# A decoder trunk in split fp32r: the first chunks of four matrix products take the high tokens first and the low tokens last

## The chip, the cores and the metric

The kernel runs on one core of one Trainium2 chip. The metric is device microseconds of one execution; the time before is the median of three runs, 1712.74 us (1710.99 to 1715.1).

## The reference

264 tokens (256 of a prompt, 8 samples) go through two layers of width 1024. Each layer: normalisation, a mixer of two gated branches (short convolution and retention), whose result `m` goes through an output projection `w_o` and is added to x; normalisation and a SwiGLU channel mixer (layer 0 dense with 3584 hidden values, layer 1 the two best of eight experts); normalisation and a gate per layer input. Cut to what matters:

```python
def mixer(...):
    ...
    m = jax.nn.sigmoid(ga) * a + jax.nn.sigmoid(gr) * r
    return m @ w_o, new_buf, new_state

x = x + mix
hn = rms_norm(x, norm_ffn_g[i])
f = swiglu(hn, w_dense_gu[i // 2], w_dense_down[i // 2])   # layer 0; moe(hn, ...) in layer 1
x = x + f
gate = jax.nn.sigmoid(rms_norm(x, norm_ple_g[i]) @ w_ple_gate[i])
x = x + gate * (p[i] @ w_ple[i])
```

The outputs are the normalised trunk of both groups and the new states.

## The kernel before, in words

**Split products.** Weights and tokens are fp32. Each operand is split in a high part (rounded to fp32r by ScalarE) and a low part (the rest, by VectorE), and a product is three matmuls: high weight by high token, high weight by low token, low weight by high token (`three`, L2097). Tokens lie transposed, in eight tiles of 128 features by 264 tokens; the high and low tiles of x are `xht` and `xlt`, those of the mixer's result are parts of `frt`.

**Weights in chunks.** A chunk is 1 MB, mostly all eight k-tiles by 256 output columns, that is two output tiles of 24 matmuls each. SP loads chunks into six buffers `raw`, ScalarE casts each to `whi` (L979), VectorE makes `wlo` (L1510); there are three buffers of each. The casts stand in each engine's program at a fixed place, two chunks ahead (`AHEAD`). A buffer of `whi` comes free when PE has begun a later chunk (`chunk_begun`).

**Order.** Each engine has its own program, and the order in each is written out by hand; they meet at semaphores alone. `free(p)` (L2088) makes PE wait until the output tile that had the PSUM bank before is taken: three banks take turns (`RING`), but for tiles with banks of their own (`in_bank`, `FREE_AFTER`), to which the first two tiles of each output projection belong. The eight tiles of the projection stand directly ahead of those of the dense block, so the dense block's tiles 0, 1 and 2 lie in the banks of projection tiles 5, 6 and 7.

**Normalisation.** The matmuls run on tokens that are not yet divided by their root mean square; only the gain is in them. Squares and their sum over the tiles are made by GpSimd (`squares`, L576), or squares by ScalarE and sums by GpSimd (`sums`, L593). The matmul `stat` (L2243) sums them over the partitions into bank 3, ScalarE takes the root (`root`), VectorE sharpens it (`recip`, four operations), and VectorE multiplies each output tile with it when it takes it out of PSUM (`take`, L1540).

**The four places.**

- Output projection, both layers: ScalarE rounds m tile by tile (`m_round`, L1089), VectorE makes the rest (`m_rest`, L1697). `chunk_late` (L2122) runs the first chunk: six k-tiles of both output tiles, and then the last two; it waits for each low token tile. VectorE adds each output tile to x (L1726), ScalarE and VectorE make the high and low tokens for the next block (L985, L1520), with the weight casts in between.
- Dense block of layer 0, first chunk: `chunk` with a wait for each low token tile; `stat(1)` stands behind the third k-tile of its second output tile.
- Last gate (layer 1): the expert block ends with `scatter` (L1934), which brings expert rows back into token order in PSUM. VectorE adds each tile to x (L1488), and the low token of the tile before it follows directly; ScalarE rounds a tile and squares the one before. The banks of scatter tiles 5, 6 and 7 are those of tiles 0, 1 and 2, so these wait for the additions. The gate's first chunk runs k by k over both tiles with a wait for each low token. The second chunk does the high weights of its first tile, `stat(5)`, the high weights of its second tile and then the low weights. Chunks three and four follow, whose last two tiles wait for VectorE's second and third `take`.
- Behind it, VectorE runs a loop over eight tiles (`ple_dve`, L1188): take, product with the gate's other factor, addition to x; ScalarE the sigmoid, the gain and the squares of the final normalisation, GpSimd their sums.

Of the kernel before, what the change touches and what calls it, by code (L numbers as in the profile page):

```python
# [36 lines left out]
T = SEQ + NB  # L37
# [114 lines left out]
def program(nc, A, O):  # L152
# [4 lines left out]
    with es:  # L157
# [613 lines left out]
        def ple_act(act, cast, root, split_x, square, l, turns=0):  # L771
            b, t = CB[l], TB[l]
            last = l == DEPTH - 1
            norm = NORM_OF["ple", l]

            def sigmoid(j):

                act.wait_ge(tile_taken, t["pg"] + j + 1)
                nc.scalar.activation(pg_tile(l, j), pg_tile(l, j), ACT.Sigmoid).then_inc(psig, 1)

            def final_tile(j):

                act.wait_ge(*x_at(6, j))
                nc.scalar.activation(xg_tile(j), x[:, j, :], ACT.Copy,
                                     scale=vec[:, GAIN[6] + j:GAIN[6] + j + 1]).then_inc(xg_done, 1)
                square(6, j)

            if last:
                root(norm)
                cast(b["pg"] + 1 + AHEAD, turns)  # L790
                for j in range(KT):
                    sigmoid(j)
                    if j >= 2:
                        final_tile(j - 2)
                final_tile(6)
                final_tile(7)
                return
            for i in range(4):
                if i > 0:
                    sigmoid(2 * i - 1)  # L800
                if i < 3:
                    cast(b["pg"] + i + AHEAD, turns)
                if i > 0:
                    split_x(3, (2 * i - 2, 2 * i - 1))
                if 0 < i < 3:
                    square(3, 2 * i - 2)
                    square(3, 2 * i - 1)
                if i == 2:
                    cast(b["pg"] + 3 + AHEAD, turns)
                sigmoid(2 * i)  # L810
            square(3, 4)
            square(3, 5)
            sigmoid(7)
            split_x(3, (6, 7))
            square(3, 6)
            square(3, 7)
            cast(CB[1]["in"] + AHEAD)
# [8 lines left out]
        def moe_act(act, cast, root, split_x, square, take_pw):  # L826
# [125 lines left out]
            cast(b + 5 + AHEAD, last * 7 + 6)  # L952
            for j in range(KT):
                split_x(5, (j,))
                if j > 0:
                    square(5, j - 1)
            square(5, 7)
            cast(CB[1]["pg"] + AHEAD, n * (NE * MOE_TURNS))
            ple_act(act, cast, root, split_x, square, 1, n * (NE * MOE_TURNS))

# [227 lines left out]
        def ple_dve(dve, v, cast, recip, take, split_x, l, turns=0):  # L1188
# [16 lines left out]

            if last:
                cast(b["pg"] + AHEAD, turns)
                recip(NORM_OF["ple", l])
                mine(0)
                mine(1)  # L1210
                cast(b["pg"] + 1 + AHEAD, turns)
                for j in range(2, KT):
                    add(j - 2)
                    mine(j)
                add(6)
                add(7)
                dve.wait_ge(sq_ready, 7)
                dve.wait_ge(sqr_done, SQR[6] + 7)
                v.tensor_tensor(nwt[:, :], sacc[:, :], sq_tile(6, 6), ALU.add).then_inc(sum_done, 1)
                return  # L1220
# [21 lines left out]
        def moe_dve(dve, v, cast, recip, take, split_x, link, n_chain, newton):  # L1242
# [243 lines left out]
            for j in range(KT):  # L1486
                dve.wait_ge(scat_ready, j + 1)
                v.tensor_tensor(x[:, j, :], PS[:, LAST_BANK[j], 0:T], x[:, j, :], ALU.add).then_inc(moe_done, 1)  # L1488
                if j > 0:
                    split_x(40, 5, j - 1)  # L1490
            split_x(40, 5, 7)
            cast(b + 5 + AHEAD, last * 7 + 6)
            ple_dve(dve, v, cast, recip, take, split_x, 1, n * (NE * MOE_TURNS))

# [255 lines left out]
        def x_split(n8):  # L1750

            return xl_ready, [n8 + k + 1 for k in range(KT)]
# [12 lines left out]
                      each=(x_split({0: 16, 1: 40}[l]) if i == 0 else None))  # L1765


        def moe_pe(pe, ready, three, tiles_hi, tile_lo, stat):
            mm = nc.tensor.matmul
            b = CB[1]["ffn"]  # L1770

# [271 lines left out]
            scatter(range(4, 8))  # L2043

            t, turns = TB[1]["pg"], n * (NE * MOE_TURNS)
            ready(CB[1]["pg"], turns)
            wide = CB[1]["pg"] % CAST
            for k in range(KT):
                pe.wait_ge(xl_ready, 40 + k + 1)
                for i in range(2):  # L2050
                    at = 256 * k + 128 * i
                    ins = three(PS[:, bank_of(t + i), 0:T], whi[:, wide, at:at + 128], wlo[:, wide, at:at + 128],
                                xht[:, k, :], xlt[:, k, :], k == 0, k == 7, k == 0 and i == 0)
                    if k == 7:
                        ins.then_inc(tile_ready, 1)
            for i in range(1, 4):
                c = CB[1]["pg"] + i
                if i == 1:
                    pe.wait_ge(hi_done, RAW * turns + c + 1)
                    tiles_hi(c, t + 2, range(KT), (0,))  # L2060
                    stat(5)
                    tiles_hi(c, t + 2, range(KT), (1,))
                    ready(c, turns)
                    tile_lo(c, t + 2, 0)
                    tile_lo(c, t + 2, 1)
                    continue
                ready(c, turns)
                for h in range(2):
                    j = 2 * i + h
# [2 lines left out]
                    for k in range(KT):  # L2072
# [2 lines left out]
                                    wlo[:, c % CAST, at:at + 128], xht[:, k, :], xlt[:, k, :], k == 0, k == 7,  # L2075
                                    k == 0 and h == 0)
                    ins.then_inc(tile_ready, 1)


        @block.tensor  # L2080
        def _(pe):
# [37 lines left out]
                        if norm is not None and n == at_tile and k == (nk - 1 if at_k is None else at_k):  # L2119
                            stat(norm)  # L2120

            def chunk_late(c, p, each, norm, ah, al):  # L2122

                ready(c)
                outs = [free(p), free(p + 1)]

                def some(n, ks):

                    for k in ks:
                        if n == 0:  # L2130
                            pe.wait_ge(each[0], each[1][k])
                        at = k * 256 + n * 128
                        ins = three(outs[n], whi[:, c % CAST, at:at + 128], wlo[:, c % CAST, at:at + 128],
                                    ah[:, k, :], al[:, k, :], k == 0, k == 7, n == 0 and k == 0)
                    return ins

                some(0, range(6))
                some(1, range(6))
                some(0, (6, 7)).then_inc(tile_ready, 1)
                if norm is not None:  # L2140
                    stat(norm)
                some(1, (6, 7)).then_inc(tile_ready, 1)

            def two_late(c, p, each, norm):

# [109 lines left out]
            for l in range(DEPTH):  # L2255
# [90 lines left out]
                pe.wait_ge(r_lo, l + 1)  # L2346
                for i in range(2):
                    chunk(b["ret"] + i, t["ret"] + 4 * i, 4, 4, frt[:, 0:4, :], frt[:, 4:8, :])
                chunk_late(b["o"], t["o"], (m_lo, [8 * l + k + 1 for k in range(8)]), None, frt[:, 8:16, :], frt[:, 16:24, :])
                for i in range(1, 4):  # L2350
                    chunk(b["o"] + i, t["o"] + 2 * i, 8, 2, frt[:, 8:16, :], frt[:, 16:24, :])
                if l == 0:
                    for hf in range(2):
                        c0, t0 = b["ffn"] + 22 * hf, t[f"gu{hf}"]
                        if hf == 0:
                            chunk(c0, t0, 8, 2, xht, xlt, each=x_split(8), norm=1, at_tile=1, at_k=2)
                        else:
                            chunk(c0, t0, 8, 2, xht, xlt)
                        chunk(c0 + 1, t0 + 2, 8, 2, xht, xlt)
# [6 lines left out]
                    pw_pe(chunk, l)  # L2366
                    ple_pe(pe, chunk, stat, 0)
                else:
                    moe_pe(pe, ready, three, tiles_hi, tile_lo, stat)

            pe.wait_ge(ms_ready, 5)

# [72 lines left out]
```

## Time and profile before

| | us |
|---|---|
| median of 3 runs | 1712.74 |
| profiled execution | 1714.31 |
| its span | 1712.1 |
| PE busy | 1693.8 |
| VectorE (DVE) busy | 1385.3 |
| ScalarE (ACT) busy | 1083.3 |
| GpSimd (POOL) busy | 182.0 |

The span is the time from the first to the last instruction of the profiled execution. PE is the matmul engine, PEld its weight loads. A row of the timeline has the start in us, the duration in us, engine, line, operation, output and inputs, a count where rows were merged, and in brackets how long the engine had been idle before and what released it. Matmuls are pipelined, so one begins before the last has ended; what they cost is the distance from start to start.

### The profile page before, as it was taken

To read this page: it belongs to the slowest core of one execution; us is meant where nothing else is said; L and a number is where in the kernel's file an instruction comes from. 1 tells how busy PE (TensorE), PEld (TensorE's weight loads), DVE (VectorE), ACT (ScalarE), POOL (GpSimd) and SP (SyncE) were. 2 spreads that over 40 slices of the span, in tenths; PEclk is the share of its full clock that TensorE was granted. 3 is DMA by queue.
4 is the path that set the end of the run, shared out by engine and by line. 5 is a ranking of instruction groups with operands and counts; after the bars stand their busy time and mean duration, and the time that the engine had idled before them with its cause. 6 is when DMAs were issued, how large, how long until landed. Compare 5 with 4: busy or idle time off the path is not lost.

```text
span 1712.1 us, 27207 instructions
## 1 busy us (share of the span) xinstructions
PE 1693.8 (99%) x10326; PEld 1516.4 (89%) x10326; DVE 1385.3 (81%) x1252; ACT 1083.3 (63%) x920; POOL 182.0 (11%) x160
## 2 busy tenths in 40 slices
PE   9999999999999999999999999999999999999997
PEld 8999999999999999878888888888888888888887
DVE  6876766556587866798898989898988988888897
ACT  5345444344553454677777777777777777777766
POOL 1211400000221113420000000000000000000002
PEclk9999999999999999999999999999999999999999
DMA  9754555655565544599999999999999999999990
GB/s 341 238 179 154 173 176 160 206 171 156 190 223 173 184 167 160 186 356 387 373 395 391 356 394 381 370 393 369 372 392 371 378 391 353 393 382 355 381 367 26
DMA packets 281003, 494.91 MB, mean 289 GB/s; under 512 B 8224, under 2 KB 127264, under 8 KB 280928
## 3 DMA queue, kind: packets, MB, share of 16 engines
q1 hardware_dynamic: 274832, 473.03, 77.3%
q0 software_dynamic: 5936, 20.64, 3.9%
q8 instruction: 55, 0.90, 0.2%
q10 hardware_dynamic: 160, 0.17, 0.0%
q14 instruction: 20, 0.16, 0.0%
HBM read 481.58 MB, written 12.23 MB: 288 GB/s over the span
## 4 chain that ended last, share of the span: by engine, by line
PE 90%; DVE 5%; ACT 2%; DMA 1%; issue 1%; POOL 0%; SPq 0%; DVEq 0%; ACTq 0%; POOLq 0%
PE PS L1882 11%; PE PS L1886 11%; PE PS L1885 11%; PE PS L2099 11%; PE PS L2102 11%; PE PS L2103 11%; PE PS L1902 6%; PE PS L1906 6%; PE PS L1905 6%; DVE wlo L1510 3%; PE PS L1920 1%; ACT whi L979 1%; DMA raw<-in_w_exp_gu 1%; PE PS L2310 1%; DMA raw<-in_w_in 1%
## 5 line engine op out<-in xcount | busy, mean ns | idle before, releaser
L1510 DVE TENSOR_TENSOR wlo<-raw,whi 128x2048 fp32r<-128x2048 f32 x450 | 1038.6, 2312 | 221.6 <-ACT whi L979 216.6
L979 ACT ACTIVATE whi<-raw 128x2048 fp32r<-128x2048 f32 x449 | 860.3, 1918 | 361.5 <-PE PS L2099 161.5
L1882 PE MATMUL PS<-whi,xh 128*128 128x512 f32 x896 | 354.9, 396 | 1.9 <-DVE wlo L1510 1.4
L1886 PE MATMUL PS<-whi,xl 128*128 128x512 f32 x896 | 349.7, 390 | 0.0
L1885 PE MATMUL PS<-wlo,xh 128*128 128x512 f32 x896 | 349.0, 389 | 0.0
L2099 PE MATMUL PS<-xh,whi 128*128 128x264 f32 x1168 | 335.5, 287 | 0.4 <-DVE xl L1520 0.4
L2102 PE MATMUL PS<-xl,whi 128*128 128x264 f32 x1168 | 332.3, 285 | 0.0
L2103 PE MATMUL PS<-xh,wlo 128*128 128x264 f32 x1168 | 332.2, 284 | 0.0
L2099 PEld LDWEIGHTS PS<-xh,whi 128*128 128x128 f32 x1168 | 221.6, 190 | 1.3 <-DVE xl L1520 0.8
L2102 PEld LDWEIGHTS PS<-xl,whi 128*128 128x128 f32 x1168 | 221.6, 190 | 0.2
L2103 PEld LDWEIGHTS PS<-xh,wlo 128*128 128x128 f32 x1168 | 220.4, 189 | 0.0
L1882 PEld LDWEIGHTS PS<-whi,xh 128*128 128x128 f32 x896 | 168.3, 188 | 37.1 <-DVE wlo L1510 3.3
L1886 PEld LDWEIGHTS PS<-whi,xl 128*128 128x128 f32 x896 | 168.1, 188 | 36.1
L1885 PEld LDWEIGHTS PS<-wlo,xh 128*128 128x128 f32 x896 | 168.5, 188 | 33.2
L1902 PE MATMUL PS<-whi,fr 128*128 128x512 f32 x448 | 175.4, 392 | 0.1
L1906 PE MATMUL PS<-whi,fr 128*128 128x512 f32 x448 | 174.5, 389 | 0.0
L1905 PE MATMUL PS<-wlo,fr 128*128 128x512 f32 x448 | 174.3, 389 | 0.0
L2099 PE MATMUL PS<-fr,whi 128*128 128x264 f32 x480 | 137.4, 286 | 1.2 <-DVE fr L1697 1.2
L2103 PE MATMUL PS<-fr,wlo 128*128 128x264 f32 x480 | 136.3, 284 | 0.0
L2102 PE MATMUL PS<-fr,whi 128*128 128x264 f32 x480 | 135.9, 283 | 0.0
L1902 PEld LDWEIGHTS PS<-whi,fr 128*128 128x128 f32 x448 | 84.1, 188 | 17.9 <-DVE wlo L1510 0.9
L1906 PEld LDWEIGHTS PS<-whi,fr 128*128 128x128 f32 x448 | 84.1, 188 | 17.7
(297 smaller groups left out, 1639.7 us busy)
## 6 DMA issues: line engine op xcount, KB each, us to landing
raw<-in_w_exp_gu SPq DMA_DIRECT2D x224, 1024.0 KB, 7.5
raw<-in_w_exp_down SPq DMA_DIRECT2D x112, 1024.0 KB, 7.0
raw<-in_w_in SPq DMA_DIRECT2D x43, 1024.0 KB, 5.1
raw<-in_w_dense_gu SPq DMA_DIRECT2D x28, 1024.0 KB, 5.0
raw<-in_w_dense_down SPq DMA_DIRECT2D x16, 896.0 KB, 5.0
raw<-in_w_o SPq DMA_DIRECT2D x8, 1024.0 KB, 5.0
raw<-in_w_ple_gate SPq DMA_DIRECT2D x8, 1024.0 KB, 6.4
scr<-in_state_tiles POOLq DMA_DIRECT2D x8, 512.0 KB, 3.9
```

Source lines behind the costliest of these rows:

```text
L979: nc.scalar.activation(whi[:, c % CAST, :], raw[:, c % RAW, :], ACT.Copy).then_inc(hi_done, 1)
L1510: v.tensor_tensor(wlo[:, c % CAST, :], raw[:, c % RAW, :], whi[:, c % CAST, :].bitcast(F32), ALU.subtract).then_inc(lo_done, 1)
L1882: ins = mm(PS[:, bank, :], gh[:, 128 * kk:128 * kk + 128], wh, start=kk == 0, stop=False)
L1885: mm(PS[:, bank, :], gh[:, 128 * kk:128 * kk + 128], wl, start=False, stop=False)
L1886: ins = mm(PS[:, bank, :], gl[:, 128 * kk:128 * kk + 128], wh, start=False, stop=kk == 7)
L1902: ins = mm(PS[:, h, :], ah, wh, start=first and kk == 0, stop=False)
L1905: mm(PS[:, h, :], ah, wl, start=False, stop=False)
L1906: ins = mm(PS[:, h, :], al, wh, start=False, stop=last and kk == 3)
L1920: ins = nc.tensor.transpose(PS[:, 4, 128 * k:128 * k + 128], aam[:, 128 * k:128 * k + 128], ident)
L2099: ins = mm(out, wh, ah, start=first, stop=False)
L2102: mm(out, wh, al, start=False, stop=False)
L2103: return mm(out, wl, ah, start=False, stop=last)
```

## The change

The output projections of both layers and the first chunk of the dense block go through a new helper `chunk_split`: it waits for the weights and for both output tiles' banks, runs for each k both weight parts on the high tokens of both tiles (`high_parts`, waits for the high tokens alone), and then the high weights on the low tokens, tile by tile (`low_parts`). `stat(1)` stands between the two low parts. In the last gate the first chunk's high parts are followed by the second chunk's high weights on the high tokens, then the low parts of both, then the second chunk's low weights; `stat(5)` moves behind the first tile of the third chunk. VectorE does all eight additions ahead of the eight low tokens, ScalarE all eight roundings ahead of the eight squares, and both cast the gate's last chunk ahead of root and `recip`. The number of matmuls is the same.

```diff
@@ ple_act (ScalarE), last gate
             if last:
+                cast(b["pg"] + 1 + AHEAD, turns)
                 root(norm)
-                cast(b["pg"] + 1 + AHEAD, turns)
@@ moe_act (ScalarE)
             for j in range(KT):
                 split_x(5, (j,))
-                if j > 0:
-                    square(5, j - 1)
-            square(5, 7)
+            for j in range(KT):
+                square(5, j)
@@ ple_dve (VectorE), last gate
                 cast(b["pg"] + AHEAD, turns)
+                cast(b["pg"] + 1 + AHEAD, turns)
                 recip(NORM_OF["ple", l])
                 mine(0)
                 mine(1)
-                cast(b["pg"] + 1 + AHEAD, turns)
@@ moe_dve (VectorE)
                 v.tensor_tensor(x[:, j, :], PS[:, LAST_BANK[j], 0:T], x[:, j, :], ALU.add).then_inc(moe_done, 1)
-                if j > 0:
-                    split_x(40, 5, j - 1)
-            split_x(40, 5, 7)
+            for j in range(KT):
+                split_x(40, 5, j)
@@ moe_pe (PE), last gate
+            high_parts(c, t, xht, (xh_ready, 40))
+            pe.wait_ge(hi_done, RAW * turns + c + 2)
             for k in range(KT):
...
+                for h in range(2):
+                    at = 256 * k + 128 * h
+                    ins = mm(PS[:, bank_of(t + 2 + h), 0:T], whi[:, (c + 1) % CAST, at:at + 128], xht[:, k, :],
+                             start=k == 0, stop=False)
+            low_parts(c, t, xlt, (xl_ready, 40))
+            for h in range(2):
+                for k in range(KT):
+                    at = 256 * k + 128 * h
+                    ins = mm(PS[:, bank_of(t + 2 + h), 0:T], whi[:, (c + 1) % CAST, at:at + 128], xlt[:, k, :],
+                             start=False, stop=False)
+                    if h == 0 and k == 0:
+                        ins.then_inc(chunk_begun, 1)
+            ready(c + 1, turns)
+            tile_lo(c + 1, t + 2, 0)
+            tile_lo(c + 1, t + 2, 1)
+            for i in range(2, 4):
                 c = CB[1]["pg"] + i
-                if i == 1:
-                    pe.wait_ge(hi_done, RAW * turns + c + 1)
-                    tiles_hi(c, t + 2, range(KT), (0,))
-                    stat(5)
-                    tiles_hi(c, t + 2, range(KT), (1,))
...
                     ins.then_inc(tile_ready, 1)
+                    if j == 4:
+                        stat(5)
@@ helpers (PE); chunk_late goes
+            def high_parts(c, p, ah, high):
+
+                for k in range(KT):
+                    pe.wait_ge(high[0], high[1] + k + 1)
+                    for n in range(2):
+                        at = 256 * k + 128 * n
+                        ins = mm(PS[:, in_bank(p + n), 0:T], whi[:, c % CAST, at:at + 128], ah[:, k, :],
+                                 start=k == 0, stop=False)
+                        if k == 0 and n == 0:
+                            ins.then_inc(chunk_begun, 1)
+                        mm(PS[:, in_bank(p + n), 0:T], wlo[:, c % CAST, at:at + 128], ah[:, k, :],
+                           start=False, stop=False)
+
+            def low_parts(c, p, al, low, norm=None):
+
+                for n in range(2):
+                    for k in range(KT):
+                        pe.wait_ge(low[0], low[1] + k + 1)
+                        at = 256 * k + 128 * n
+                        ins = mm(PS[:, in_bank(p + n), 0:T], whi[:, c % CAST, at:at + 128], al[:, k, :],
+                                 start=False, stop=k == KT - 1)
+                    ins.then_inc(tile_ready, 1)
+                    if norm is not None and n == 0:
+                        stat(norm)
+
+            def chunk_split(c, p, ah, al, high, low, norm=None):
+
                 ready(c)
+                for n in range(2):
+                    free(p + n)
+                high_parts(c, p, ah, high)
+                low_parts(c, p, al, low, norm)
@@ main loop (PE)
-                chunk_late(b["o"], t["o"], (m_lo, [8 * l + k + 1 for k in range(8)]), None, frt[:, 8:16, :], frt[:, 16:24, :])
+                chunk_split(b["o"], t["o"], frt[:, 8:16, :], frt[:, 16:24, :], (m_hi, 8 * l), (m_lo, 8 * l))
...
                         if hf == 0:
-                            chunk(c0, t0, 8, 2, xht, xlt, each=x_split(8), norm=1, at_tile=1, at_k=2)
+                            chunk_split(c0, t0, xht, xlt, (xh_ready, 8), (xl_ready, 8), 1)
```

## Rows read from the trace of the kernel before

**Rows 1.** The page: busy time by engine, and the chain that ended last by engine.
```profile
PE 1693.8 (99%) x10326; PEld 1516.4 (89%) x10326; DVE 1385.3 (81%) x1252; ACT 1083.3 (63%) x920; POOL 182.0 (11%) x160
...
PE 90%; DVE 5%; ACT 2%; DMA 1%; issue 1%; POOL 0%; SPq 0%; DVEq 0%; ACTq 0%; POOLq 0%
```

**Rows 2.** Waits of PE: total us, times, longest.
```profile
PE PS L2099 <- DVE fr L1697: 1.2, 4, 0.3
...
PE PS L2099 <- DVE xl L1520: 0.4, 2, 0.3
```

**Rows 3.** Timeline of PE at the first chunk of layer 0's output projection.
```profile
190.91 0.29 PE L2099 MATMUL PS<-fr,whi 128*128 128x264 f32 x1
...
192.65 0.39 PE L2099 MATMUL PS<-fr,whi 128*128 128x264 f32 x1 [0.27 <-DVE fr L1697]
...
193.12 0.29 PE L2099 MATMUL PS<-fr,whi 128*128 128x264 f32 x1
```

**Rows 4.** Timeline of ACT and of DVE, same place.
```profile
193.23 0.42 ACT L1089 ACTIVATE fr<-z 128x264 fp32r<-128x264 f32 x1 [0.47 <-POOL z L675]
...
195.50 2.29 DVE L1510 TENSOR_TENSOR wlo<-raw,whi 128x2048 fp32r<-128x2048 f32 x1 [1.38 <-ACT whi L979]
```

**Rows 5.** Timeline of PE at the dense block's first chunk, up to the second's start.
```profile
214.15 0.29 PE L2099 MATMUL PS<-xh,whi 128*128 128x264 f32 x1
...
217.53 0.39 PE L2099 MATMUL PS<-xh,whi 128*128 128x264 f32 x1 [0.26 <-DVE xl L1520]
...
219.09 0.61 PE L2248 MATMUL PS<-sacc,con 128*128 128x264 f32 x2
...
221.38 0.28 PE L2099 MATMUL PS<-xh,whi 128*128 128x264 f32 x1
```

**Rows 6.** Timeline of DVE and of ACT, same place.
```profile
215.02 0.89 DVE L1726 TENSOR_TENSOR x<-PS,x 128x264 f32<-128x264 f32 x2
...
222.73 0.78 DVE L1543 TENSOR_TENSOR z<-PS,rstd 128x264 f32<-128x264 f32 x2
...
215.47 0.99 ACT L985 ACTIVATE xh<-x,small 128x264 fp32r<-128x264 f32 x2 [3.21 <-DVE x L1726]
```

**Rows 7.** Timeline of PE and of DVE behind layer 1's output projection.
```profile
694.12 1.11 PE L1790 MATMUL PS<-idr,xl 128*88 128x128 f32 x12
...
693.76 0.89 DVE L1726 TENSOR_TENSOR x<-PS,x 128x264 f32<-128x264 f32 x2
```

**Rows 8.** Timeline of PE at the last gate.
```profile
1674.97 0.39 PE L1940 MATMUL PS<-pl,xh 128*128 128x264 f32 x1 [1.10 <-DVE x L1488]
...
1675.35 0.36 PE L2099 MATMUL PS<-xh,whi 128*128 128x264 f32 x1
...
1684.03 0.71 PE L2248 MATMUL PS<-sacc,con 128*128 128x264 f32 x2 [0.41 <-POOL sacc L601]
```

**Rows 9.** Timeline of DVE at the last gate.
```profile
1672.54 0.76 DVE L1488 TENSOR_TENSOR x<-PS,x 128x264 f32<-128x264 f32 x2
...
1686.05 0.42 DVE L1535 TENSOR_SCALAR nwt<-PS 128x264 f32<-128x264 f32 x1
...
1687.91 0.77 DVE L1543 TENSOR_TENSOR z<-PS,rstd 128x264 f32<-128x264 f32 x2
...
1691.72 0.43 DVE L1543 TENSOR_TENSOR z<-PS,rstd 128x264 f32<-128x264 f32 x1
...
1693.00 0.43 DVE L1543 TENSOR_TENSOR z<-PS,rstd 128x264 f32<-128x264 f32 x1
...
1700.35 0.43 DVE L1543 TENSOR_TENSOR z<-PS,rstd 128x264 f32<-128x264 f32 x1 [1.10 <-PE PS L2103]
```

**Rows 10.** Timeline of ACT at the last gate.
```profile
1673.54 0.91 ACT L985 ACTIVATE xh<-x,small 128x264 fp32r<-128x264 f32 x2
...
1684.78 0.48 ACT L999 ACTIVATE sq_root<-PS,epsb 128x264 f32<-128x264 f32 x1 [1.35 <-PE PS L2248]
```

**Rows 11.** GpSimd's sums at the last gate, by line: duration ns min/median/max.
```profile
L601 POOL TENSOR_TENSOR sacc<-sacc,pg__51 x6: 825/830/2675, 1676.8 to 1681.3; 128x264 f32<-128x264 f32 x6
```

More of the change, by code:

```diff
@@ L1765, in ple_pe, with moe_pe @@
                       each=(x_split({0: 16, 1: 40}[l]) if i == 0 else None))
-        def moe_pe(pe, ready, three, tiles_hi, tile_lo, stat):
+        def moe_pe(pe, ready, three, high_parts, low_parts, tile_lo, stat):
             mm = nc.tensor.matmul
@@ L2045, in moe_pe @@
             t, turns = TB[1]["pg"], n * (NE * MOE_TURNS)
-            ready(CB[1]["pg"], turns)
-            wide = CB[1]["pg"] % CAST
+            c = CB[1]["pg"]
+            ready(c, turns)
+            high_parts(c, t, xht, (xh_ready, 40))
+            pe.wait_ge(hi_done, RAW * turns + c + 2)
             for k in range(KT):
[L2049 to L2056, printed above, removed]
-                c = CB[1]["pg"] + i
-                if i == 1:
-                    pe.wait_ge(hi_done, RAW * turns + c + 1)
-                    tiles_hi(c, t + 2, range(KT), (0,))
-                    stat(5)
-                    tiles_hi(c, t + 2, range(KT), (1,))
[L2063 to L2066, printed above, removed]
+                for h in range(2):
[14 more added lines that the diff above has]
+            for i in range(2, 4):
+                c = CB[1]["pg"] + i
                 ready(c, turns)
@@ L2120, in chunk @@
                             stat(norm)
-            def chunk_late(c, p, each, norm, ah, al):
-                ready(c)
[L2125 to L2142, printed above, removed]
+            def high_parts(c, p, ah, high):
[20 more added lines that the diff above has]
+            def chunk_split(c, p, ah, al, high, low, norm=None):
+                ready(c)
+                for n in range(2):
+                    free(p + n)
+                high_parts(c, p, ah, high)
+                low_parts(c, p, al, low, norm)
             def two_late(c, p, each, norm):
@@ L2368, in _ @@
                 else:
-                    moe_pe(pe, ready, three, tiles_hi, tile_lo, stat)
+                    moe_pe(pe, ready, three, high_parts, low_parts, tile_lo, stat)
             pe.wait_ge(ms_ready, 5)
```

## The prediction

> **What bounds the kernel now.** I read the page first: its table of busy times and its chain of waits. TensorE (PE) is busy for 1693.8 of the 1712.1 us, and 90% of the chain that ended last is PE work [rows 1]. No matmul is added or removed here, so only PE's idle time, about 18 us, can change, and the tail behind its last matmul. The list of waits of PE says how little of that lies at the edited chunks: two waits in each output projection and two in the dense block, under 2 us in all by its figures [rows 2]. I then opened the timeline of PE at each edited chunk, since what a wait costs there is the distance between matmul starts, restart included. The unit is the spacing of the 128x264 matmuls: 174 of them lie between 193.12 and 214.15 us, 0.121 us each [rows 3, 5].
>
> **Output projection, layer 0.** Before: the triples k=3, 4, 5 of tile 0 take from 190.91 to 193.12, where nine matmuls unhindered take 1.09; so 1.12 us are lost, waiting for the low tokens 4 and 5 [rows 3]. After: the high parts wait for ScalarE's rounding alone. The chunk starts nine matmuls ahead of 190.91, at 189.82, and comes to k=7 after 28 of them, at 193.21. The rounding of tile 7 ends at 193.23+0.42=193.65 [rows 4], so PE goes on at 193.70: 0.49 lost, and 0.11 for the restart (the first matmul behind a wait lasts 0.39 instead of 0.28 [rows 3]). Lost after: 0.60, saved: 0.52 us. The low tokens are there by 194.12 (VectorE has been idle since then, 1.38 us ahead of its cast at 195.50 [rows 4]), before the low parts begin at 194.3. VectorE's next additions stand behind that cast, which waits for ScalarE, so they come no earlier.
>
> **Dense block, first chunk.** Before: it starts at 214.15, waits twice for low tokens, the second time until 217.53, and the next chunk starts at 221.38 [rows 5]. From 217.53 these are 27 matmuls (3.27), the restart (0.11) and the statistics matmul, which is left with 3.85-3.38=0.47. The high/low order takes both waits away: high token 7 is rounded at 215.47+0.99=216.46 [rows 6], before PE would need it. But the new helper asks for both PSUM tiles before its first matmul, where the old one asked for the second only behind 24 matmuls. The dense block's second tile lies in the bank of output tile 6 (three banks in turn, eight output tiles ahead), which is free when VectorE has added tile 6 to x. That addition is the first of the two from 215.02 on, 0.43 long: 215.45 [rows 6]. It follows a chain of weight casts between ScalarE and VectorE that the projection's 0.52 us doesn't move. PE, in program order, could be there at 214.15-0.52=213.63 and stands until 215.51, with all behind it. Then restart 0.11, 48 matmuls 5.81, statistics 0.47: 221.90 for the start of the next chunk, **0.52 us later** than before, the projection's gain already used up. Behind that the statistics come some 1.4 us later than at 219.09, VectorE's first takes, at 222.73 before [rows 6], about 0.8 later; PE needs them for the fourth tile at 224.8, against 224.0. Covered; if it weren't, what is missing there would be added. No wait of PE stands between this and layer 1 that doesn't follow PE itself, so the 0.52 stays.
>
> **Output projection, layer 1.** Its stalls and savings are those of layer 0 (1.1 and 0.5 us; the two waits are in the same row [rows 2]). But behind it PE transposes tokens, twelve matmuls from 694.12 on, the last four of which (from about 694.76) need all output tiles added, and VectorE ends that at 693.76+0.89=694.65 [rows 7]. Only 0.1 us of the 0.52 is left. Sum so far: +0.52-0.1 = +0.4 us.
>
> **Last gate.** Additions ahead of low parts: VectorE's eight additions then run 0.34 us apart from 1672.54 on [rows 9], and the scatter for the last tile, which needs the third, starts at 1673.70 instead of 1674.97. The gate's first matmul comes at 1674.08 instead of 1675.35 [rows 8], 1.27 us earlier; ScalarE rounds a tile in 0.41-0.45 from 1673.54 on [rows 10], PE uses it up in four matmuls (0.485), so the high parts don't wait. The price is in what was pushed back. The statistics matmul stood behind 64 of the gate's matmuls; now it stands behind 120 (32 high, 16 high of the second chunk, 16 and 16 low, 16 of its low weights, 24 of tile 4): 1674.08+0.11+120x0.121 = 1688.7, against 1684.03 [rows 8], although it had waited only 0.41 there. And the squares, which lay between the roundings, now follow all eight: the first at 1676.8, GpSimd's first of seven sums, which needs two of them, at 1677.7.
>
> Those sums meet VectorE's casts. One takes 0.83 us; one that fell on a cast took 2.675 [rows 11], so the two engines took turns there. In the new order three weight casts lie where five of the sums do: two sums before the first cast, one after each of the three (about 2.85 each, cast 2.2 and sum 0.65), then two alone. I get 1677.7+1.7+3x2.85+1.7 = 1689.7 at worst, and 1677.7+7x0.84 = 1683.6 if they never met; I take 1689.3, near the first, for VectorE has no other work then. So the statistics start at 1689.3 rather than 1688.7.
>
> The Trainium skill, page "SBUF — State Buffer", section "Who interferes with whom", says that a VectorE instruction with two SBUF inputs and a GpSimd instruction reading SBUF hold a shared port for the whole instruction, and that the second blocks. The 2.675 us row agrees; by the rule the sum is the one taken, without it the tail comes out 0.6 us shorter.
>
> From the statistics to VectorE's third take: before, 1684.03 to 1691.72, with two waits for casts between, which now lie earlier. After: statistics 0.71 [rows 8], root 0.48 [rows 10], 0.1 for hand-overs, four operations 1.86 (1686.05 to 1687.91 [rows 9]): the first take at 1692.45. Then for the first tile the take 0.43, the gate function 0.43 (a ScalarE pass of this size [rows 10]), product and sum 0.93 (a step of the loop, 1.28 from 1691.72 to 1693.00, less the 0.35 of a take [rows 9]), 0.05 for hand-overs: the third take at 1694.3, **2.6 us later** than 1691.72. From there the loop of three VectorE operations per tile runs as before, when it was through by 1699.25 and VectorE then waited 1.10 for PE's last tile, until 1700.35 [rows 9]. So VectorE has 1.1 of slack, and 2.6-1.1 = **+1.5 us**. PE's own last matmul comes up to 1.5 us earlier than before (it waits for VectorE's second take ahead of tile 6), and nobody waits for it: the tail's bound changes from PE to VectorE.
>
> **Sum.** +0.4+1.5 = +1.9 us on the profiled execution's 1714.31 (span 1712.1 and 2.2 around it). That execution lay 1.6 above the median, so I put the change on the median: 1712.74+1.9 = **1714.6 us**. That is 0.11%; 0.2%, or 3.4 us, is about what a measurement of this kernel can tell from no change.
>
> **Rivals.**
> 1. GpSimd's sums don't meet the casts, and the statistics go at PE's own 1688.7: tail +0.9, in all +1.3, 1714.0. For: squares and casts both moved. Against: by the order of the code VectorE's three casts follow its last low token, at 1678.5, nearly without a break. Chance 0.13.
> 2. Faster: the dense block doesn't stand at its start and VectorE's loop is not the bound at the end. Then the dense block gains 1.99 over my figure (it would end its chunk at 213.63+5.81+0.47=219.91, 1.47 before 221.38), layer 1 its 0.1, the tail PE's 1.3 of earlier start and 0.5 of the statistics wait: 1.5+0.1+1.8 = 3.4, so 1709.3. It decides if output tile 6 is added before 213.6 and VectorE has over 2.6 us of slack; the rows say 215.45 and 1.1. Chance 0.07.
> 3. Slower: VectorE's closing loop, now without its pause, meets GpSimd's last five sums one after the other. The step from 1691.72 to 1693.00 took 1.28, the four from there to 1699.25 took 6.25, 0.28 more each, 1.1 in all, for the sums that they met. If they meet as much again, and the statistics come another 0.8 late: 1.9+1.1+0.8 = +3.8, 1716.5. It decides once GpSimd's sums end past 1689.7. Chance 0.18.
>
> The forecast has 0.58 (own range 1713.4 to 1716), something else 0.04. Same within 0.2% takes all of the forecast, rival 1 and a little of rival 3: 0.76; slower 0.18; faster 0.06. The range goes from 1710.5, most of the way to rival 2, to 1718, past rival 3, as medians of three alone scatter by 2 us (1710.99 to 1715.1).
>
> **What would show it.** In the new profile: one PE wait of 1.5 to 2 us at the dense block's first matmul, released by VectorE's addition, and none inside its chunk; each projection chunk with one short wait, released by ScalarE; layer 1's expert stage starting with the shift of layer 0 and no less; the gate's first matmul some 1.3 us earlier after the scatter; the statistics matmul behind tile 4, released by GpSimd; VectorE without the pause of 1.10 before the last take. The prediction is wrong if PE starts the dense block without a wait, if VectorE still pauses before the last tile, or if the time from the gate's first matmul to the end is not about 2.8 us longer than 1712.1-1675.35.

## The result and the profile after

The changed kernel took 1719.83 us (median of seven; 1716.51 to 1721.24), the kernel before 1712.74 beside it: a ratio of 1.0035, 95% interval 1.0025 to 1.0044. That is 6.0 us more (4.3 to 7.5), where +1.9 was forecast; the time lies outside the range. The ratio is taken over all runs; the medians alone lie 7.1 apart, as the changed kernel's times fall into two groups (1716.5 to 1717.7 and 1719.8 to 1721.2). The profiled execution took 1721.24, its span is 1719.1: 7.0 over the span of before.

The page of the changed kernel, busy time and chain, as in [rows 1]:

```profile
PE 1695.5 (99%) x10326; PEld 1518.0 (88%) x10326; DVE 1385.7 (81%) x1252; ACT 1082.8 (63%) x920; POOL 184.1 (11%) x160
...
PE 82%; DVE 7%; issue 6%; ACT 2%; DMA 1%; POOL 1%; SPq 0%; DVEq 0%; POOLq 0%; ACTq 0%
```

The same matmuls keep PE busy for 1.7 us longer, and idle time grew by 5.3 (1719.1-1695.5 against 1712.1-1693.8). Seven microseconds can't be found in such sums; they are found at the edited places, one after the other.

**Dense block, first chunk** (timeline of PE, changed kernel; answers to [rows 5]):

```profile
213.68 0.28 PE L2104 MATMUL PS<-fr,wlo 128*128 128x264 f32 x1
215.81 0.36 PE L2129 MATMUL PS<-xh,whi 128*128 128x264 f32 x1 [1.85 <-DVE x L1724]
...
216.87 0.42 PE L2129 MATMUL PS<-xh,whi 128*128 128x264 f32 x1
217.09 0.42 PE L2133 MATMUL PS<-xh,wlo 128*128 128x264 f32 x1
...
222.28 0.61 PE L2260 MATMUL PS<-sacc,con 128*128 128x264 f32 x2
...
223.69 0.28 PE L2100 MATMUL PS<-xh,whi 128*128 128x264 f32 x1
```

PE could start at 213.80 and waits for VectorE's addition of o tile 6 until 215.81. But from 216.87 on the matmuls stand 0.22 apart instead of 0.121. The same stretch in windows (stretch, length, PE's busy time and matmuls, granted clock, DMA share, GB/s):

```profile
213.80:215.80 2.00, 0.16 (x2) 1.00 0.13 18
215.80:216.80 1.00, 0.98 (x8) 1.00 0.85 279
216.80:220.20 3.40, 3.40 (x18) 0.51 0.61 216
220.20:223.60 3.40, 3.40 (x28) 0.99 0.32 96
```

TensorE's clock was granted at 0.51, the 1.2 GHz level, for 3.4 us, a microsecond after PE had stood still for 1.85. The next chunk starts at 223.69 against 221.38.

**Last gate** (VectorE, then GpSimd; answers to [rows 9, 11]):

```profile
1675.12 2.80 DVE L1487 TENSOR_TENSOR x<-PS,x 128x264 f32<-128x264 f32 x8
1677.83 3.32 DVE L1518 SCALAR_TENSOR_TENSOR xl<-x,small,xh 128x264 fp32r<-128x264 f32 x8
1681.07 2.29 DVE L1508 TENSOR_TENSOR wlo<-raw,whi 128x2048 fp32r<-128x2048 f32 x1
...
1686.86 2.86 DVE L1508 TENSOR_TENSOR wlo<-raw,whi 128x2048 fp32r<-128x2048 f32 x1 [0.74 <-ACT whi L978]
1694.12 0.43 DVE L1533 TENSOR_SCALAR nwt<-PS 128x264 f32<-128x264 f32 x1 [4.41 <-ACT sq_root L998]
...
1697.85 0.43 DVE L1541 TENSOR_TENSOR z<-PS,rstd 128x264 f32<-128x264 f32 x1
...
1705.40 0.43 DVE L1541 TENSOR_TENSOR z<-PS,rstd 128x264 f32<-128x264 f32 x1
```

```profile
1680.23 3.73 POOL L601 TENSOR_TENSOR sacc<-pg__51 128x264 f32<-128x264 f32 x1 [89.43 <-issue]
1684.05 8.76 POOL L601 TENSOR_TENSOR sacc<-sacc,pg__51 128x264 f32<-128x264 f32 x6
```

GpSimd's first sum began at 1680.23 and ended at 1683.96, just behind VectorE's first weight cast (1681.07+2.29=1683.36). By these rows it got nowhere while VectorE went from its last low tokens into that cast without a break. Seven sums took 12.6 us, against 8.05 before (1675.92 to 1683.97). PE at the same place (answers to [rows 8]), and its end:

```profile
1676.76 0.36 PE L2129 MATMUL PS<-xh,whi 128*128 128x264 f32 x1
...
1692.86 0.71 PE L2260 MATMUL PS<-sacc,con 128*128 128x264 f32 x2 [1.33 <-POOL sacc L601]
...
1708.92 0.90 PE L2391 MATMUL PS<-con,scr 128*128 128x128 f32 x3 [0.82 <-ACT scr L784]
...
1711.61 0.56 PE L2403 MATMUL PS<-con,scr 128*128 128x1 f32 x2
```

Since the gate begins at another time in each trace (last section), I measure the gate from VectorE's first addition of the scatter (1672.54 before, 1675.12 after). "Factors" is VectorE's first operation on the final norm's factors; e5, e6, e8 and e10 are runs below.

| us from the first addition | statistics | last take | factors | span's end |
|---|---|---|---|---|
| before | 11.49 | 27.81 | 33.01 | 39.56 |
| changed | 17.74 | 30.28 | 37.38 | 43.98 |
| e5, six sums left out | 16.25 | 28.70 | 35.03 | 41.57 |
| e6, PE kept going at the end | 17.75 | 30.31 | 35.99 | 42.57 |
| e8, statistics earlier, sums shared | 15.25 | 29.14 | 34.83 | 41.39 |
| e10, six sums left out, statistics earlier | 13.34 | 25.79 | 31.48 | 38.06 |

So of the span's 7.0 us, 2.16 come at the dense chunk (2.31, less 0.15 of shift ahead of it), 0.27 between it and the scatter, 2.47 up to the last take and 1.95 behind it.

### The profile page after: what moved, and what is told of

The parts are those of the page before. It is cut to its first block, busy times and chain, and to the rows that moved or that the text cites. A ratio compares the mean times of both kernels' runs of the same rounds, so it can differ in the third digit from the quotient of the medians.

```text
span 1719.1 us, 27208 instructions
## 1 busy us (share of the span) xinstructions
PE 1695.5 (99%) x10326; PEld 1518.0 (88%) x10326; DVE 1385.7 (81%) x1252; ACT 1082.8 (63%) x920; POOL 184.1 (11%) x160
## 4 chain that ended last, share of the span: by engine, by line
PE 82%; DVE 7%; issue 6%; ACT 2%; DMA 1%; POOL 1%; SPq 0%; DVEq 0%; POOLq 0%; ACTq 0%
PE PS L1880 11%; PE PS L1884 11%; PE PS L1883 10%; PE PS L2100 10%; PE PS L2103 10%; PE PS L2104 10%; PE PS L1900 5%; PE PS L1904 5%; PE PS L1903 5%; DVE wlo L1508 4%; ACT whi L978 1%; PE PS L1918 1%; PE PS L2322 1%; DVE z L1541 1%; DMA raw<-in_w_in 1%
## 5 line engine op out<-in xcount | busy, mean ns | idle before, releaser
L2100 PE MATMUL PS<-xh,whi 128*128 128x264 f32 x1136 | 326.1, 287 | 0.4 <-DVE z L1541 0.4
L2103 PE MATMUL PS<-xl,whi 128*128 128x264 f32 x1136 | 323.3, 285 | 0.0
L2104 PE MATMUL PS<-xh,wlo 128*128 128x264 f32 x1136 | 323.1, 284 | 0.0
L2100 PEld LDWEIGHTS PS<-xh,whi 128*128 128x128 f32 x1136 | 215.5, 190 | 0.8 <-issue 0.6
L2103 PEld LDWEIGHTS PS<-xl,whi 128*128 128x128 f32 x1136 | 215.6, 190 | 0.2
L2104 PEld LDWEIGHTS PS<-xh,wlo 128*128 128x128 f32 x1136 | 214.5, 189 | 0.0
L2100 PE MATMUL PS<-fr,whi 128*128 128x264 f32 x448 | 127.9, 286 | 0.0
L2104 PE MATMUL PS<-fr,wlo 128*128 128x264 f32 x448 | 127.3, 284 | 0.0
L2103 PE MATMUL PS<-fr,whi 128*128 128x264 f32 x448 | 126.8, 283 | 0.0
```

The costliest lines, as they stand in the source:

```text
L2100: ins = mm(out, wh, ah, start=first, stop=False)
L2103: mm(out, wh, al, start=False, stop=False)
L2104: return mm(out, wl, ah, start=False, stop=last)
```

## The experiments

Ratios are to runs of the kernel before on the same chip; 0.001 is 1.7 us. How far a run lies below the changed kernel is taken from the two ratios (the changed kernel's is 1.0035, +6.0 us). The intervals reach 1.5 to 2.4 us to either side, so times don't tell two variants apart that differ by 2 us or less; the traces do.

**e1: the dense chunk back in the old order.**
```
- chunk_split(c0, t0, xht, xlt, (xh_ready, 8), (xl_ready, 8), 1)
+ chunk(c0, t0, 8, 2, xht, xlt, each=x_split(8), norm=1, at_tile=1, at_k=2)
```


> The dense block's first chunk is back in the old order; the output projections and the last gate stay changed. Theory A (two lost stretches: TensorE's wait for the addition of o tile 6 with the slower matmuls behind it costs 2.2 us, the gate and the end behind its last take cost 4.4 us): the next chunk of the dense block starts within 0.3 us of the kernel before's 221.38, and the time falls 2.2 us below the changed kernel's, to about +3.8 us over the kernel before. Theory B (the prediction: the dense chunk cost only 0.5 us, all else came later): 0.5 us below the changed kernel, about +5.5. Theory C (what the dense chunk lost was hidden again before the MoE layer began): no difference to the changed kernel, +6.

1717.05, ratio 1.0030 (1.0019 to 1.0041): +5.1 (3.3 to 7.0), 0.9 below the changed kernel. This doesn't tell A (+3.8) from B (+5.5) or C (+6). The trace does for the chunk: no clock loss in it, and it takes 7.7 us from PE's arrival to the next chunk, 7.23 before (PE arrives 0.5 later there and waits for the same low tokens), 9.89 changed. So 2.2 come back, as A has it; B's 0.5 is too small. In this execution the MoE layer took 1.7 more than in the changed kernel's (981.5 against 979.8, last section). The next chunk came at 219.95, not near 221.38, for a reason that has nothing to do with the edit: see the last section.

**e2: the last gate as before.** Its four parts, `moe_pe`'s gate, VectorE's and ScalarE's loops behind the scatter and `ple_dve`/`ple_act`, are the old text; for VectorE:
```
             v.tensor_tensor(x[:, j, :], PS[:, LAST_BANK[j], 0:T], x[:, j, :], ...)
-        for j in range(KT):
-            split_x(40, 5, j)
+            if j > 0:
+                split_x(40, 5, j - 1)
+        split_x(40, 5, 7)
```


> The last gate with its additions, casts and matmuls as in the kernel before; the output projections and the dense chunk stay changed. Theory A: 4.4 us below the changed kernel, that is +1.6 to +2.2 us over the kernel before, and the first gate matmul to the span's end as long as before; all that is left is the dense chunk's 2.2 us. Theory B (the gate cost the predicted 1.5 us and the rest of the loss is the dense block's): +4.5 us over the kernel before.

1714.44, ratio 1.0015 (1.0005 to 1.0024): +2.6 (0.9 to 4.1), 3.4 below the changed kernel. First addition to the end: 39.55, as before, 4.4 less than in the changed kernel. In its dense chunk the clock falls again:

```profile
214.44 0.36 PE L2128 MATMUL PS<-xh,whi 128*128 128x264 f32 x1 [1.82 <-DVE x L1726]
...
216.02 0.42 PE L2128 MATMUL PS<-xh,whi 128*128 128x264 f32 x1
```

So the gate is the larger part, 4.4 by the trace, and the dense chunk some 2: A, not B, whose +4.5 lies outside the interval.

**e3: no wait ahead of the dense chunk.**
```
+ IN_BANK[TB[0]["gu0"] + 1] = 4
+ FREE_AFTER[TB[0]["gu0"] + 1] = TB[0]["o"] + 1
```


> The changed kernel, but the second tile of the dense block's first chunk goes to PSUM bank 4 (free once o tile 1 has been added in) instead of bank 7 (free once o tile 6 has). The wait of 1.85 us ahead of the chunk goes. Theory A (the wait, and the slower clock after it, is what the chunk lost): 48 matmuls at 0.121 from about 213.8, next chunk at about 220.1, 3.6 us earlier than in the changed kernel, time about 3.5 us below it (+2.5 over the kernel before); granted clock 1.0 over the chunk. Theory B (the order itself is slow, with the alternating weights or the token tiles arriving late): the chunk's matmuls stand at 0.22 again or wait for tokens, next chunk after 221.4, gain under 2 us.

In the trace as A has it: 48 matmuls from 213.84 at 0.121, granted clock 1.00, next chunk at 220.58, 3.1 earlier than in the changed kernel (with a wait of 0.20 for GpSimd's sums inside the chunk). The windows show it:

```profile
214.00:220.00 6.00, 5.80 (x47) 1.00 0.53 175
```

The order itself is not slow. In time it gave less than the 3.5: 1718.24, ratio 1.0029 (1.0018 to 1.0039), 1.0 below the changed kernel. In the trace 0.9 went in the MoE layer (980.7 against 979.8), whose waits for weights differ from one execution to the next (last section).

**e4: the wait filled with matmuls.**
```
  free(p)
+ if norm == 1:
+     pe.wait_ge(idr_done, 1)
+     for i in range(15):
+         mm(PS[:, 7, 0:T], idr[:, :], ph[:, 0, :], start=True, stop=True)
  free(p + 1)
```


> The changed kernel with 15 matmuls of the identity (their result is not read; bank 7 is not used, they go to a tile that the chunk overwrites) put into TensorE's wait ahead of the dense block's first chunk, so that it still waits for the addition of o tile 6 but isn't idle. Theory A (of the chunk's 2.2 us, 0.5 are the wait and 1.6 the clock that fell after it): granted clock 1.0 in the chunk, its 48 matmuls at 0.121, next chunk at about 222.1, time 1.6 us below the changed kernel. Theory B (the clock falls for what happens in the chunk itself): the clock falls to 0.5 all the same and the time stays the changed kernel's.

PE's timeline and the window that showed 0.51 in the changed kernel:

```profile
212.50 1.98 PE L2155 MATMUL PS<-ph,idr 128*128 128x264 f32 x15
214.33 0.39 PE L2129 MATMUL PS<-xh,whi 128*128 128x264 f32 x1
```
```profile
216.80:220.20 3.40, 3.40 (x29) 1.00 0.22 74
```

PE begins the chunk 1.83 after its arrival (2.01 in the changed kernel), but the clock stays at 1.00: next chunk at 220.75, 8.25 after arrival, 1.64 less than the changed kernel's 9.89. This separates wait and clock: of 2.7 us over the old chunk, 1.0 are the wait (8.25-7.23) and 1.6 the clock. Time 1717.27, ratio 1.0029 (1.0018 to 1.0039), 1.0 below the changed kernel, which doesn't contradict A's 1.6 and can't show it. In all five traces with the wait (changed, e2, e5, e6, e10) the clock falls in this chunk, in the seven without it doesn't.

**e5: GpSimd adds two squares only.**
```
- tiles = {0: 4, 6: 6}.get(norm, KT)
+ tiles = {0: 4, 5: 2, 6: 6}.get(norm, KT)
```


> The changed kernel, but for the last gate's norm GpSimd adds only the first two of the eight squares (six of its seven additions are left out, so the statistics are not the reference's). Theory A (GpSimd's sums, run against VectorE's casts, set when the statistics matmul goes, and VectorE's loop follows it): the statistics go when TensorE reaches them, 1.3 us earlier relative to the first addition of the scatter (17.74 us behind it in the changed kernel, 16.4 here), the last take comes 1.3 earlier (30.28 to 29.0), time 1 to 1.5 us below the changed kernel. Theory B (the statistics' place in TensorE's own order, behind tile 4, is what makes them late, and the sums cost nothing beside it): under 0.4 us in either. In both the last take stays over a microsecond later than the kernel before's 27.81.

Statistics and last take 1.5 and 1.6 earlier; PE no longer waits, and the third cast is as short as the others:

```profile
1691.58 0.61 PE L2260 MATMUL PS<-sacc,con 128*128 128x264 f32 x2
```
```profile
1687.07 2.29 DVE L1508 TENSOR_TENSOR wlo<-raw,whi 128x2048 fp32r<-128x2048 f32 x1 [0.75 <-ACT whi L978]
```

The time, 1720.16 with five runs (ratio 1.0040, 1.0027 to 1.0054), doesn't show the 1.6: there A missed, though the stretch in the trace bears it out (41.57 against 43.98; of these 2.4, 0.8 lie behind the last take, where PE's clock fell later). And 0.9 of the last take's delay remains, where both theories had over 1.

**e6: PE kept going at the end.** Ahead of each of the last four tiles' transposes:
```
+ for i in range((7, 8, 1, 6)[k - 4]):
+     nc.tensor.transpose(PS[:, 0, 384:512], xg_tile(0)[:, 0:128], ident)
```


> The changed kernel with 22 transposes whose result is not read put into TensorE's pauses ahead of its last 12 transposes (7, 8, 1 and 6 of them, into a part of PSUM that the last transposes overwrite). Theory A (of the 1.9 us that the end behind the last take grew by, about 1.2 are TensorE's clock, which fell because it stood between those transposes, the rest the sums that VectorE's last additions meet): granted clock 1.0 until the last statistics matmul, last take to VectorE's copy of the final factors 5.9 us (7.10 in the changed kernel, 5.20 before), time 0.7 to 1.2 us below the changed kernel. Theory B (the clock falls whatever TensorE does there): no difference.

The first fence is the changed kernel's end, the second this one's:

```profile
1705.00:1709.00 4.00, 1.69 (x10) 0.93 0.02 4
1709.00:1712.30 3.30, 3.17 (x15) 0.50 0.00 0
```
```profile
1707.00:1711.00 4.00, 3.40 (x28) 1.00 0.00 0
1711.00:1713.00 2.00, 1.39 (x13) 1.00 0.00 0
```

The clock stays, and the last take to the factors takes 5.68 instead of 7.10. So 1.4 of the end's 1.95 is PE's pauses and the clock that fell for them, 0.5 the GpSimd sums that VectorE's operations behind it meet (a product 0.73 instead of 0.42, the last addition 0.86 instead of 0.43, less what VectorE had waited there for GpSimd before); this last part is read from the rows and no run took it out. The 1.4 is this execution's. In the four other traces with these four pauses (e1, e3, e4, e5) the clock falls at other moments of the end, and last take to factors takes 6.33 to 7.11, which is 0.65 to 1.4 over e6. In e8 and e10 only two of the pauses are left, the clock stays up to the factors, and it takes 5.69. The time again doesn't tell: 1719.13 (ratio 1.0041, 1.0027 to 1.0055); the profiled execution lost 4.2 in MoE waits, where the changed kernel's lost 1.4.

**e7: both projections changed, dense chunk with bank 4, old gate** (e2's and e3's edits together).

> Output projections as changed, the dense block's first chunk as changed but with PSUM bank 4 for its second tile (no wait for the addition of o tile 6), and the last gate as in the kernel before. If what the dense chunk gains (1.3 us against the kernel before, 0.5 of it from the o chunk) lasts through the MoE layer: 1.0 to 1.5 us below the kernel before. If the MoE layer takes it back in waits for its weight stream, as it took 1.0 of the 3.2 us that the chunk gained in the run with bank 4 over the changed kernel: 0 to 0.7 us below the kernel before.

1712.37, ratio 0.9998 (0.9989 to 1.0008): the best version of the study, but not shown to beat the kernel before. In its trace the MoE layer took 2.0 longer than before (981.0 against 979.0), as the second expectation has it.

**e8: statistics earlier, sums shared with PE, bank 4.**
```
- tiles = {0: 4, 6: 6}.get(norm, KT)
+ tiles = {0: 4, 5: 5, 6: 6}.get(norm, KT)
...
  tile_lo(c + 1, t + 2, 1)
+ stat(5, 5)     # sacc of five squares, then ones x squares 5, 6, 7
...
```


> The changed kernel with bank 4 for the dense chunk's second tile, and in the last gate the statistics earlier: GpSimd adds five of the eight squares only, TensorE adds the other three itself in the statistics matmul (3 more of about 0.25 to 0.47 us each) and issues it right behind the second chunk's low weight parts, ahead of the third chunk. Theory A (the late statistics are what the gate lost; TensorE's own 192 matmuls and earlier start would give 1.3 us): statistics about 13.5 us behind the first addition (17.74 in the changed kernel, 11.49 before), last take 27.0 to 27.8 behind it (30.28; before 27.81), TensorE without a pause before its last gate matmul, time 4 to 5 us below the changed kernel and 0 to 1.5 below the kernel before. Theory B (VectorE's loop behind three casts can't hold that pace whatever the statistics do): last take still over 29 us behind the first addition.

A's numbers for the gate are missed: the sums still waited for VectorE's casts (3.73 for the first, 6.28 for the three behind it), so the statistics came at 15.25 and needed 1.34 more for the three squares (VectorE's first operation on them begins 2.60 behind their start, 1.26 in the changed kernel). The last take, 29.14, is where B has it; e10 shows that B's reason is not the cause.

```profile
1676.03 3.73 POOL L603 TENSOR_TENSOR sacc<-pg__51 128x264 f32<-128x264 f32 x1 [88.40 <-issue]
1679.84 6.28 POOL L603 TENSOR_TENSOR sacc<-sacc,pg__51 128x264 f32<-128x264 f32 x3
```
```profile
1686.16 0.71 PE L2261 MATMUL PS<-sacc,con 128*128 128x264 f32 x2 [1.76 <-POOL sacc L603]
1686.71 1.50 PE L2264 MATMUL PS<-pg__51,con 128*128 128x264 f32 x6
```

1714.94, ratio 1.0008 (0.9999 to 1.0017): 4.6 below the changed kernel, as A has it, but not below the kernel before. By the trace the dense chunk gives 3.1 of that and the gate 2.6 (43.98-41.39).

**e9: the output projections alone.**

> Only the output projections' first chunks are changed; dense block and last gate as in the kernel before. Theory A (the o chunks are no part of the loss; each saves 0.5 us of TensorE's pauses, and what is saved in layer 0 is held back wherever TensorE waits for something else later): 0 to 1 us below the kernel before, and the changed kernel's loss is then the dense chunk's and the gate's alone. Theory B (the o chunks' order costs TensorE its clock or the MoE layer an unlucky start): over 1 us above the kernel before.

1712.91, ratio 1.0003 (0.9994 to 1.0012): no gain and no loss. A.

**e10: e5 with the statistics ahead of the third chunk.**

> The changed kernel, with six of GpSimd's seven additions for the last gate's norm left out (so the statistics are not the reference's) and the statistics matmul moved ahead of the third chunk. Theory A (in the changed gate the last take follows the statistics by 12.5 us, which is VectorE's own chain of root, two takes and six additions with takes, so the two delays of the statistics, 1.5 by the sums and the rest by their place in TensorE's order, are the whole loss of the gate up to the last take): statistics 13.4 us behind the first addition (17.74 in the changed kernel), last take about 26 behind it (30.28; before 27.81), now by TensorE's own pace, and from there to VectorE's copy of the final factors 5.2 to 5.7. Theory B (VectorE's loop is slower in the changed gate for another reason): last take over 27.5.

Statistics at 13.34, last take at 25.79:

```profile
1686.58 0.60 PE L2259 MATMUL PS<-sacc,con 128*128 128x264 f32 x2
```
```profile
1699.03 0.43 DVE L1541 TENSOR_TENSOR z<-PS,rstd 128x264 f32<-128x264 f32 x1
```

From statistics to last take: 12.54 (changed), 12.45 (e5), 12.45 (here); in e8 13.89, of which 1.34 are its extra squares, so 12.55. VectorE's chain has one length, and what sets the last take is when the statistics go. With them early, and six sums left out, the gate ends 1.5 before the old one (38.06 against 39.56). The whole kernel, with its dense wait, took 1713.97 (1.0006, 0.9997 to 1.0015).

## Why the prediction was wrong

The direction, the places and the releasers were right; two terms of the sum were mis-sized and one was missing.

- **Output projections: right.** PE reaches the dense block at 213.80, 0.5 earlier once 0.15 of shift is taken off (with two short waits in the chunk, not one). Layer 1's gain was held back at the token transposes, as said; e9 shows nothing left of both.
- **Dense chunk: the wait right, the matmuls behind it mis-priced.** "48 matmuls 5.81" took 0.121 us each from rows in which PE had not stood. The wait came (until 215.81, forecast 215.51), and e4, with PE kept going, needs 8.25 from arrival to the next chunk: the forecast's 221.90-213.63 = 8.27. The changed kernel needs 9.89. The missing 1.6 is the clock, named by no step. The Trainium skill, page "TensorE: Matmul & The Clock Gate", section on the HAM clock gate, says that the clock is gated down unless the engine's activity holds it up; 0.51 behind a pause of 1.85 and 1.00 with the pause filled agree. The trace of before had a warning: near its start PE stands still for 1.78, and a microsecond later the clock is granted at 0.50 (last section). A pause of nearly 2 us in the sum was a reason to look there.
- **Statistics: the mechanism right, too small.** Forecast 1689.3 against 1684.03, +5.3; it came at +6.25. The sums were mis-sized: the first was not squeezed in ahead of the first cast, as "two sums before the first cast" had it; it took 3.73, and the seven ended 0.9 later than the forecast's 1689.3 (at 1692.81, with 2.58 of shift). By e5 the sums cost 1.5 of the delay, PE's own order the rest. The take of the third tile followed by 4.99, forecast 5.0, and VectorE's pause ahead of the last take is gone, as forecast. The last take is +2.47 late instead of +1.5: the 0.95 that the statistics were.
- **Behind the last take: the missing term.** The forecast let the end run as before. It is 1.95 longer: PE, now ahead of VectorE, stands between the last transposes, and its clock falls under the last statistics (1.4, e6; 0.65 to 1.4 in five traces); VectorE's last operations meet GpSimd's sums (0.5, read from the rows). Both follow from "the tail's bound changes from PE to VectorE", which the forecast stated and didn't price.
- **Rivals.** Rival 3's deciding point was passed (the sums ended at 1692.81, which is 1690.2 once the shift of 2.58 is taken off, past its 1689.7), and its statistics came late; but the loop from third to last take, 7.55, was as fast as before without the pause (8.63-1.10), so its other half did not happen. Rival 2's gate is near what e10 shows, but only with six sums left out and the statistics ahead of the third chunk.
- **The forecast's own sign.** From the gate's first matmul to the end it had 2.8 us more than 1712.1-1675.35=36.75; it is 1719.1-1676.76=42.34, 5.6 more.

1.6, 0.95 and 1.95 make 4.5; the forecast's 1.9 and these give 6.4, against 6.0 (4.3 to 7.5) in the times. That the two meet so closely is partly luck: the 1.95 is one execution's (1.1 to 1.9 in five traces), and the MoE layer's scatter of 4 us lies over it.

## What to carry to other kernels

Price a new pause of TensorE with the clock that may fall behind it, and price the end again when its bound moves from one engine to another: an engine that is ahead is an engine that stands still. Ahead of moving a statistics matmul, look at who follows it: with the casts moved ahead of it, everything behind it was one VectorE chain of 12.5 us, so each further microsecond of delay came out at the last take. A helper that asks for two buffers at its start waits for the later of them.

## What the hardware showed that was not expected

- **Clock losses that come and go.** Ten of twelve traces show stretches of about 3.4 us at the 1.2 GHz level (1.7 us of clock) at three places that no edit touches: near 9, near 135 and near 614 us. The profile of before has all three, those of e1 and e9 none, the others one or two. Without the one near 135 PE comes to the dense chunk at 212.27 (e1) and 212.35 (e9), with it at 213.80 (changed kernel), 1.5 us later. What decides them was not tried. By these traces a pause is neither needed nor enough. Near 135 and 614 the profile has no pause of PE over 0.1 us in the nine microseconds ahead of the fall; from 134 to 140 PE of the kernel before is busy all the time at a mean clock of 0.72 (third line below), which the sentence of the Trainium skill cited above does not account for. Near 9 us the clock fell where PE had paused for 1.78 to 2.09 (before, first two lines; e2, e4), but not where it had paused for 1.76 (e5); and behind e8's pause of 1.76 ahead of the gate's statistics it stayed at 1.00 (last line). So that the pause costs its clock is shown for the dense chunk, by five traces and e4, and not for every pause of about that length.

```profile
6.30:8.10 1.80, 0.06 (x1) 1.00 1.02 390
9.10:12.50 3.40, 3.13 (x15) 0.50 1.09 344
134.00:140.00 6.00, 6.00 (x39) 0.72 0.45 176
```
```profile
1686.10:1690.50 4.40, 4.33 (x29) 1.00 0.00 0
```

- **The MoE layer is no fixed length.** From its token transposes to the scatter's first addition the same instructions took 979.0 to 983.0 us in twelve traces; PE's waits there for VectorE's casts of streamed weights added up to 1.0 to 4.2. Gains of a microsecond ahead of it (e3, e7, e9) can't be told from that in the times. Whether an early start makes those waits longer stays open.
- **GpSimd can be kept out over several VectorE instructions.** Its first sum, 0.76 before, took 3.73 in every trace with the new order (e5 too), until VectorE paused. The Trainium skill, page "SBUF — State Buffer", section "Who interferes with whom", has the lock for one instruction; that GpSimd, first kept out by a low token, was kept out by the next VectorE instruction too is what these rows add. It isn't always so: in the kernel before, a sum that waited for a cast went in ahead of the next cast, which follows without a break and lasts 2.83 instead of 2.29:

```profile
1681.30 2.67 POOL L601 TENSOR_TENSOR sacc<-sacc,pg__51 128x264 f32<-128x264 f32 x1
1683.30 2.83 DVE L1510 TENSOR_TENSOR wlo<-raw,whi 128x2048 fp32r<-128x2048 f32 x1
```

What decides who is let in was not tried.
